# A third pair of weight tiles in seven products for eight in the first down projection, and the last x strip's moves on SyncE

**Profiler page.** The page is one execution under the profiler, slowest core; times in us unless marked ns, Lnnn a source line. Parts: engine busy times, 40 slices in busy tenths (PEclk is TensorE's granted clock), DMA queues, the critical chain, the costliest instruction groups (busy, mean ns, idle before and its releaser), DMA issues.

```text
span 1453.3 us, 19000 instructions
## 1 busy us (share of the span) xinstructions
PE 1435.4 (99%) x6726; PEld 1200.3 (83%) x6726; DVE 1124.5 (77%) x1363; ACT 762.5 (52%) x954; POOL 61.4 (4%) x90
## 2 busy tenths in 40 slices
PE   8999999999999999999999999999999999999997
PEld 6888888888888888888888888888888888888786
DVE  6976776668655566767799999688999999978764
ACT  7544444544454554556455555445655556544644
POOL 3021001100111000000000000000000000000000
PEclk9999999999999999999999999999999999999999
DMA  7666565565655566776566677456766666756851
GB/s 212 202 189 173 160 216 174 174 174 174 183 165 174 174 203 211 237 247 240 178 199 219 228 250 241 164 171 217 233 216 198 189 219 234 261 159 233 275 188 58
DMA packets 183681, 291.16 MB, mean 200 GB/s; under 512 B 18808, under 2 KB 67888, under 8 KB 183344
## 3 DMA queue, kind: packets, MB, share of 16 engines
q1 hardware_dynamic: 177776, 284.15, 61.4%
q10 hardware_dynamic: 5824, 5.94, 1.3%
HBM read 275.87 MB, written 2.11 MB: 191 GB/s over the span
## 4 chain that ended last, share of the span: by engine, by line
PE 93%; DVE 2%; ACT 1%; DMA 1%; POOL 1%; ACTq 1%; issue 1%; DVEq 0%; POOLq 0%
PE acc L1833 26%; PE acc L1809 16%; PE acc L1838 13%; PE acc L1814 8%; PE acc L1688 8%; PE acc L1697 4%; PE side L1964 3%; PE side L1961 2%; PE side L1962 2%; PE acc L1961 2%; PE acc L1962 2%; PE acc L1964 2%; PE side L1809 1%; PE side L1814 1%; ACTq L288 1%
## 5 line engine op out<-in xcount | busy, mean ns | idle before, releaser
L1341 DVE TENSOR_TENSOR l_ring<-w_ring,h_ring 128x1024 fp32r<-128x1024 f32 x340 | 404.8, 1220 | 68.1 <-ACT h_ring L789 60.9
L1008 DVE TENSOR_TENSOR ls<-ws,hs 128x1024 fp32r<-128x1024 f32 x216 | 262.2, 1235 | 160.2 <-ACT hs L572 156.3
L572 ACT ACTIVATE hs<-ws 128x1024 fp32r<-128x1024 f32 x216 | 225.5, 1057 | 269.8 <-PE acc L1814 114.4
L789 ACT ACTIVATE h_ring<-w_ring 128x1024 fp32r<-128x1024 f32 x260 | 268.6, 1055 | 159.5 <-PE acc L1838 127.4
L1833 PE MATMUL acc<-h_ring,xg 128*128 128x512 f32 x1152 | 284.8, 389 | 1.3 <-ACT h_ring L789 1.3
L1833 PEld LDWEIGHTS acc<-h_ring,xg 128*128 128x128 f32 x1152 | 216.1, 188 | 46.9 <-ACT h_ring L789 1.3
L1809 PE MATMUL acc<-hs,hn 128*128 128x512 f32 (+1 forms) x704 | 171.9, 387 | 0.0
L1838 PE MATMUL acc<-l_ring,xg 128*128 128x512 f32 x576 | 153.9, 389 | 0.0
L1809 PEld LDWEIGHTS acc<-hs,hn 128*128 128x128 f32 x704 | 127.1, 188 | 24.2
L807 ACT ACTIVATE h_ring<-w_ring 128x1024 fp32r<-128x1024 f32 x80 | 84.8, 1062 | 113.1 <-DVE w_ring L1380 50.5
L1688 PE MATMUL acc<-hn,hs 128*128 128x512 f32 x560 | 139.5, 393 | 1.0 <-DVE hn L1048 0.7
(11 more groups left out here) (306 smaller groups left out, 1696.7 us busy)
## 6 DMA issues: line engine op xcount, KB each, us to landing
ws<-in_w_in SPq DMA_DIRECT2D x152, 512.0 KB, 4.4
w_ring<-in_w_ffn_gate SPq DMA_DIRECT2D x88, 512.0 KB, 5.6
w_ring<-in_w_ffn_up SPq DMA_DIRECT2D x88, 512.0 KB, 4.5
w_ring<-in_w_ffn_down SPq DMA_DIRECT2D x88, 512.0 KB, 5.9
ws<-in_w_out SPq DMA_DIRECT2D x32, 512.0 KB, 5.0
w_ring<-in_w_ple_gate SPq DMA_DIRECT2D x32, 512.0 KB, 4.2
t_cols<-t_rows SPq DMA_DIRECT2D x264, 32.0 KB, 2.1
ws<-in_w_o_b SPq DMA_DIRECT2D x16, 512.0 KB, 4.0
```

Source lines behind the costliest of these rows:

```text
L572: act.activation(hs[:, j, :], ws[:, j, :], ACT.Copy).then_inc(h_split, 1)
L789: act.activation(h_ring[:, i % H_SLOTS, :], w_ring[:, j, :], ACT.Copy).then_inc(h_split, 1)
L1008: dve.tensor_tensor(ls[:, j, :], ws[:, j, :], hs[:, j, :].bitcast(F32), ALU.subtract).then_inc(l_split, 1)
L1341: dve.tensor_tensor(l_ring[:, j, :], w_ring[:, j, :], h_ring[:, i % H_SLOTS, :].bitcast(F32), ALU.subtract).then_inc(l_split, 1)
```

**Old kernel.**

| what | value |
|---|---|
| median of 3 runs | 1455.09 us (1453.88 to 1455.24) |
| the profiled execution's own time | 1455.06 us |
| its span, from first to last instruction | 1453.3 us |
| PE busy | 1435.4 us, 99% of the span |
| DVE, ACT, POOL busy | 77%, 52%, 4% |
| PE's granted clock, mean | 0.998 of 2.4 GHz |
| DMA, mean | 200 GB/s |

**Computes.**

```python
    h = rmsnorm(x, g_ffn[i])
    x = x + (jax.nn.silu(h @ w_ffn_gate[i]) * (h @ w_ffn_up[i])) @ w_ffn_down[i]

    h = rmsnorm(x, g_ple[i])
    x = x + jax.nn.sigmoid(h @ w_ple_gate[i]) * (p[i] @ w_ple_proj[i])
return rmsnorm(x, g_final)
```

**Patch.** There are three edits.

First, the first down part gets three groups in each strip. Its strips have 26 piece numbers for 24. PE's order is now: plain chunks 3 to 8 (i to i+5), group 0, chunk 9, chunk 3 of the upper columns, group 1 (i+12), one plain piece, group 2 (i+17), five plain pieces. The token sums of the third pair have tiles of their own (`xd_more`), since the place beside the others is taken; they lie where `t_cols` and `e_u` lie in other stages. ACT and DVE make them in the first strip between groups 1 and 2.

Second, since the third pair needs units 0 and 1, `sum_parts` moves one unit later (from the end of unit 1 to that of unit 2, and with it from 7 to 8 in the second part), with all three groups in both parts, and the four block sums now all stand at the end of unit 3 (and 9).

Third, at the start of the embedding stage SP issues all 16 moves of the last x strip. ACT takes that strip's squares, and the load of `g_final`, ahead of the high parts of i+4 to i+6, then the root, two more high parts, and the strip's columns (`new_high(1, 3)`) behind them. DVE's list follows.

```diff
-DOWN_GROUPS = (2, 3)
-DOWN_AT = ((6, 12), (6, 12, 18))
+DOWN_GROUPS = (3, 3)
+DOWN_AT = ((6, 12, 17), (6, 12, 18))
 STRIPS = tuple(2 * (DOWN_CH[half] + DOWN_GROUPS[half]) for half in range(2))
-UP_FROM = 8
+UP_FROM = (5, 8)
+XS_OF = (2, 4)
...
+    xd_more = sb("xd_more", 184, [2, 2, 2, P], F32R)
...
             if at == PLE_CH + 4:
                 move_quads(sp, T_PLE + N_WIDE - 1, 0)
+                move_quads(sp, T_PLE + N_WIDE - 1, 1)
...
-                if i + at + 4 < up:
-                    piece_highs(i + at + 4, 2)
+                if at != DOWN_AT[half][2]:
+                    piece_highs(i + at + 4, DOWN_AT[half][2] - at - 4)
+                    if half == 0 and m == 0:
+                        act.wait_ge(ff_ready, HALF)
+                        act.activation(xd_more[:, 0, :, :, :], d_sum[:, 2, :, :, :], ACT.Copy).then_inc(xs_high, 1)
...
             act.activation(e_g[:, 0, :], side[:, 0, :], ACT.Copy).then_inc(d_first, 1)
-            piece_highs(up + H_SLOTS, 3)
             if half == 1:
+                piece_highs(up + H_SLOTS, 3)
...
-                piece_highs(i + 4, 2)
-                move_quads(act, T_PLE + N_WIDE - 1, 1)
-                piece_highs(i + 6, 2)
-                new_high(1, 3)
                 squares(1, 3)
                 act.dma_start(g_out[:, :], g_final.partition_broadcast(P)).then_inc(g_out_loaded, 16)
+                piece_highs(i + 4, 3)
                 root(1)
+                piece_highs(i + 7, 2)
+                new_high(1, 3)
+                piece_highs(i + 9, 6)
                 act.wait_ge(rms_ready, 2)
...
-            d = d_sum[:, 0:DOWN_GROUPS[half], :, :, :]
-            if u == LAST_UNITS[half] - 3:
+            d = d_sum[:, :, :, :, :]
+            if u == LAST_UNITS[half] - 2:
                 if half == 1:
-                    dve.wait_ge(xs_ready, 2)
+                    dve.wait_ge(xs_ready, 3)
                 dve.wait_ge(ff_ready, u)
-                sum_parts(d, ff, DOWN_GROUPS[half])
-            elif u == LAST_UNITS[half] - 2:
+                sum_parts(d, ff, GROUPS)
+            elif u == LAST_UNITS[half] - 1:
                 block_sums_0_2(d)
-            elif u == LAST_UNITS[half] - 1:
                 block_sums_1_3(d)
...
+                if half == 0 and m == 0 and at != DOWN_AT[0][2]:
+                    dve.wait_ge(xs_high, 3)
+                    dve.tensor_tensor(xd_more[:, 1, :, :, :], d_sum[:, 2, :, :, :], xd_more[:, 0, :, :, :].bitcast(F32),
+                                      ALU.subtract).then_inc(xs_ready, 1)
...
-            piece_low(end)
+            if half == 1:
+                piece_low(end)
...
-            down_chunk(i + 11, half, m, groups + 7, gate_banks, going, False)
-            strip_products(half, m, 1)
-            up, first = groups, second
-            if half == 1:
+            if half == 0:
+                down_chunk(i + 11, half, m, groups, up_banks, second, False)
+                strip_products(half, m, 1)
+                down_chunk(i + 16, half, m, groups + 1, up_banks, going, False)
+            else:
...
+            strip_products(half, m, 2)
+            for e in range(UP_FROM[half]):
+                c = DOWN_CH[half] - UP_FROM[half] + e
+                down_chunk(end - UP_FROM[half] + e, half, m, c, up_banks, going, e == UP_FROM[half] - 1)
```

More of the change, by code:

```diff
@@ L455, in load_strips @@
             load_down(i + 10, half, n, groups + 6)
-            load_down(i + 11, half, n, groups + 7)
+            load_down(i + 11, half, n + 1 - half, (groups, groups + 7)[half])
             load_down(i + 12, half, n, 1)
@@ L891, in strips @@
             end = i + STRIPS[half]
-            up = end - UP_FROM
+            up = end - UP_FROM[half]
             if m == 0:
                 act.wait_ge(s_summed, 2 + half)
-                dst = (xd_high[:, :, :, :], xs[:, 0, :, :, :])[half]
-                act.activation(dst, d_sum[:, 0:DOWN_GROUPS[half], :, :], ACT.Copy).then_inc(xs_high, 1)
+                dst = (xd_high[:, :, :, :, :], xs[:, 0, :, :, :, :])[half]
+                act.activation(dst, d_sum[:, 0:2 + half, :, :, :], ACT.Copy).then_inc(xs_high, 1)
             raw_high(i + DOWN_AT[half][0])
@@ L915, in strips @@
             if m == 0:
-                act.wait_ge(xs_ready, 2 + half)
+                act.wait_ge(xs_ready, XS_OF[half])
             else:
@@ L963, in _ @@
                 squares(2, n - 1)
-            piece_highs(i + 8, 7 if n == 0 else min(5, I_END - i - 8))
+                piece_highs(i + 8, min(5, I_END - i - 8))
             if n < N_WIDE - 1:
@@ L1548, in strips @@
             if m == 0:
-                dve.wait_ge(xs_high, 2 + half)
+                dve.wait_ge(xs_high, XS_OF[half])
                 high = (xd_high[:, :, :, :, :], xs[:, 0, :, :, :, :])[half]
                 low = (xd_low[:, :, :, :, :], xs[:, 1, :, :, :, :])[half]
-                dve.tensor_tensor(low, d_sum[:, 0:DOWN_GROUPS[half], :, :, :], high.bitcast(F32), ALU.subtract).then_inc(xs_ready, 1)
+                dve.tensor_tensor(low, d_sum[:, 0:2 + half, :, :, :], high.bitcast(F32), ALU.subtract).then_inc(xs_ready, 1)
             sum_4(first)
@@ L1585, in strips @@
                 turn_quads(x_tok, WIDE * n)
-            piece_lows(end + 1, 3)
-            if half == 1:
+            if half == 0:
+                piece_low(end + 3)
+            else:
+                piece_lows(end + 1, 3)
                 new_low(1, n)
@@ L1622, in _ @@
                 piece_lows(i + 4, 4)
[L1623 to L1627 removed]
+            if n > 0:
+                piece_lows(i + 8, min(5, I_END - i - 8))
             if n < N_WIDE - 1:
@@ L2001, in sums @@
             def sums(q, b):
+                if half == 0 and g == 2:
+                    return [xd_more[:, part, q, b, :] for part in range(2)]
                 if half == 0:
@@ L2008, in strip_products @@
                 pe.wait_ge(e_ready, done)
-                pe.wait_ge(xs_ready, 2 + half)
+                pe.wait_ge(xs_ready, XS_OF[half])
+            elif g == 2 and m == 0 and half == 0:
+                pe.wait_ge(xs_ready, 3)
             elif g == 0:
@@ L2063, in strips @@
             down_chunk(i + 10, half, m, groups + 6, gate_banks, going, False)
-            down_chunk(i + 11, half, m, groups + 7, gate_banks, going, False)
-            strip_products(half, m, 1)
-            up, first = groups, second
-            if half == 1:
-                down_chunk(i + 16, half, m, 11, gate_banks, going, False)
-                down_chunk(i + 17, half, m, up, up_banks, first, False)
-                strip_products(half, m, 2)
-                up, first = up + 1, going
-            for e in range(UP_FROM):
-                down_chunk(end - UP_FROM + e, half, m, up + e, up_banks, first if e == 0 else going, e == UP_FROM - 1)
+            if half == 0:
+                down_chunk(i + 11, half, m, groups, up_banks, second, False)
+                strip_products(half, m, 1)
+                down_chunk(i + 16, half, m, groups + 1, up_banks, going, False)
+            else:
+                down_chunk(i + 11, half, m, groups + 7, gate_banks, going, False)
+                strip_products(half, m, 1)
+                down_chunk(i + 16, half, m, 11, gate_banks, going, False)
+                down_chunk(i + 17, half, m, groups, up_banks, second, False)
+            strip_products(half, m, 2)
+            for e in range(UP_FROM[half]):
+                c = DOWN_CH[half] - UP_FROM[half] + e
+                down_chunk(end - UP_FROM[half] + e, half, m, c, up_banks, going, e == UP_FROM[half] - 1)
         for m in range(2):
```

33 lines of the change are left out of this document (17 added, 16 removed).

**Outcome.** The kernel needs nearly the same time, 0.38% more.

The changed kernel takes 1459.25 us (median of 9 runs, 1458.85 to 1461.46); the kernel before took 1454.0 (median of 9 runs, 1453.53 to 1455.62). The ratio is 1.0038, 95% interval 1.0029 to 1.0046: slower by 0.4%. The profiled execution took 1459.92 us, its span is 1458.0 us for 1453.3, its mean granted clock 0.997.

A forecast was written before the change was run, and what follows sets the result against it. PE, busy for 99% of the span, was taken as the bound. Matmuls -1.36, wait at i+5 +4.29, token sums +1.79 and embedding stage -1.30 give +3.42 on 1455.06: 1458.5 us; range 1456.4 to 1460.4, somewhat over 0.8.

The forecast's parts named there:

- six matmuls: First down part: each of two strips makes 21 matmuls of 24, all on the path, -1.36 us.
- wait at i+5: First down part, first strip: PE's piece i+5 takes chunk 8, waits for DVE's `ff_low(4)` and starts 4.15 us late.
- restart behind it: Behind the stop at i+5: a stop costs a little more than itself, 0.14 us added.
- sums, units 2 and 3: Ends of units 2 and 3: token sums on DVE delay PE's next group, +0.31 and +0.74 us.
- sums, units 7 to 9: Ends of units 7, 8 and 9: moved token sums change PE's waits by -0.31, +0.31 and +0.74 us.
- third group, strip ends: First down part: DVE's extra work, about 4.4 us a group, and results leaving PSUM later cost nothing on the path, 0.
- embedding stage: Start of that stage: 1.89 us of waits behind ACT's moves go, i+4 starts 0.59 late; sum -1.30 us.
- rival (c): Behind the stop at i+5: PE's clock falls to half for 3.5 us, losing 1.8 us: 1460.3 us; chance 0.09.
- The columns of the last x strip: Embedding stage: SP's sixteen moves take 2 x 4.96 us; the two tiles needed at i+9 are met by some 0.7 us.

The follow-up runs named there:

- order: The changed kernel, but in the first strip i+5 takes chunk 3 of the upper columns, and chunks 8 and 9 stand at i+10 and i+11: 1454.17 us.
- warm: The changed kernel with 17 matmuls, whose result nobody uses, ahead of the wait at i+5 of the first strip: 1459.4 us.
- warm13: The changed kernel with 13 matmuls, whose result nobody uses, ahead of the wait at i+5 of the first strip: 1459.45 us.
- ple2: The changed kernel with the high and low parts of i+4 and i+5 ahead of the last x strip's squares in the embedding stage: 1459.22 us.
- ple_only: The kernel before with the third edit alone (all 16 moves of the last x strip on SP, embedding-stage lists as changed): 1453.29 us.

**Why the prediction was right, and where its size was off.**

The direction and every place were as forecast; by the stages:

| step of the prediction | forecast | measured |
|---|---|---|
| six matmuls | -1.36 | -1.36 (order against before) |
| wait at i+5 | +4.15 | +4.14 |
| restart behind it | +0.14 | +1.70 |
| sums, units 2 and 3 | +1.05 | +1.07 (209.44 to 210.51) |
| sums, units 7 to 9 | +0.74 | +0.74 (249.19 to 249.93) |
| third group, strip ends | 0 | 0 (order: 104.72 + 1.36 = 106.08) |
| embedding stage | -1.30 | -1.25 (99.58 to 98.33) |

One term was mis-sized: "the difference, 0.14" for the restart at i+5. It was taken from a stop of 0.17 us, and a stop of 4.14 us is another thing: the clock was at half behind it, and the piece took 1.70 us too long. This is rival (c), priced at 1.8 and given 0.09. Rows 11 had the fall some 3.5 us behind the last matmul and the stop was to be 4.0, so the rows spoke for it more than that chance says. With 1.70 for 0.14 the sum is 4.98 and the time 1460.0; the profiled execution took 1459.92.

That the median came within 0.8 us of the forecast is in part luck. On the medians the change is 1459.25 - 1454.0 = 5.25 us, and 3.42 were forecast. The sum started from 1455.06, which three runs bore out; the median of nine is 1.06 lower, and that made up for over half of the 1.83 us that the forecast lacked. The median is also 0.7 under the profiled execution; what the half clock cost in the other executions no trace shows.

By the Trainium skill (TensorE: Matmul & The Clock Gate, Part 1) half clock is the resting state and activity releases it. The trace agrees: the clock came back only after 3.4 us of matmuls at half rate, and with matmuls in the stop (warm, warm13) it did not fall there.

Two smaller points. The columns of the last x strip did come in time, with SP's sixteen moves in 10.52 us for 9.92. But the forecast looked at the columns alone; the high part of i+9, queued behind them on ACT, was the next to be late (ple2). And the offer of the first edit, 1.36 us, was real (order): it was lost because the order of the plain chunks was shifted with the groups, which put the last unit's chunk 4 us ahead of its operand.

**What to carry to other kernels.**

When a list of work moves up by one, look for the element in it whose input is made last, and place that one by hand; here one swap of chunks was worth 5 us, more than the matmuls saved. Price a stop of TensorE with the clock in mind: here one of 0.2 us cost itself and 0.14, one of 2.4 us itself and 0.15 or 0.18 in the two executions that were profiled, and one of 4.1 us itself and 1.6 to 1.8 more, as the clock was at half for 3.4 us. For a stop of 2 to 4 us give a range and not one price. Work that nobody waits for yet (sums of a later stage) belongs behind the operands of the very next product, and a table by stages shows at once where an edit's gain went.

**What was not expected of the hardware.**

The eight moves ahead of the embedding stage took a microsecond longer to issue, on SP and ACT at once, in all four profiled kernels whose PE list was 13 to 17 matmuls longer than the changed kernel's (5.95 to 6.27 us on SP), and 4.95 to 4.97 in all the others. Eight moves at 1222 to 1231 do the same: 5.35 to 5.97 us in the six kernels whose PE list is 6 to 17 matmuls longer (the kernel before, 5.97, and ple_only are among them), where it cost PE nothing, and 4.95 to 4.98 in the other eight. A kernel whose critical stage hangs on DMA issues can so lose 1 us by instructions added elsewhere.

The traces say what falls on such moves. Among the DMA queues of each page is one that it calls instruction, with 50 packets of 16 KB:

```profile
q8 instruction: 50, 0.82, 0.2%
```

From the FFN on the fourteen traces hold 351 groups of eight moves on SP (the sixteen moves of the last x strip, where SP issues them all, left out). 79 of them took more than 5.3 us, and in each of the 79 a packet of this queue was under way; none without one took more than 5.12. In the four kernels with slow moves ahead of the embedding stage the packet came 3.8 us behind the first move, in the ten others the next one came 12.8 us or more behind it. The Trainium skill (Runtime: NRT & Kernel Launch, Instruction fetch mechanics) says that engines fetch their instructions in blocks by a DMA queue of their own. The packets agree with that; whose instructions they are, and why the issue of moves stands still meanwhile, no run here shows.
